# Context rows of the last three tiles of an output projection, behind the tokens of the last

### What does this kernel compute?

```python
# even layer, d_model 1024, 512 tokens (lat) and 256 context rows (ctx)
y_lat = concat([oa * silu(ag), ob * silu(bg)], -1) @ w_out
y_ctx = concat([oa_c * silu(c_ag), ob_c * silu(c_bg)], -1) @ w_out
x_lat = x_lat + g_l * y_lat
x_ctx = x_ctx + g_c * y_ctx
# odd layer: modulation, norm, first projections
sh_l, sc_l, g_l = split(silu(c) @ mod_w[1] + mod_b[1], 3)
h_lat = rms_norm(x_lat, norm_g[1]) * (1 + sc_l) + sh_l
h_ctx = rms_norm(x_ctx, norm_g[1]) * (1 + sc_c) + sh_c
cv, cgl, cg, dq, dk, dv, dg = split_cols(h_lat @ w_in, widths)   # u0 and u1 are cv and cgl
```

### Which lines change?

The context products of tiles 5, 6 and 7 of `wo2` are taken out of their tiles. The tokens of tiles 5, 6 and 7 follow each other; the context of tile 5 comes behind the tokens of tile 7, that of tile 6 behind the sums of squares, that of tile 7 behind the spread, where idle products stood (10 and 6). VectorE's context additions for these tiles stand behind the last token tile, behind the inverse, and behind the whole apply. The spread goes to bank 7 instead of 5. The late modulation chunks are loaded, weighed and multiplied earlier, and the weight chunks 1 to 3 of `u0` are rounded at other places of ScalarE's program.

```diff
@@ -146,6 +146,8 @@
 MOD_CHUNKS = 3 * D_MODEL // MOD_COLS
 
 MOD_LATE = 2 * D_MODEL // MOD_COLS
+
+WO2_SPLIT = 5
 
 
 def each(name, n, start=0):
@@ -402,7 +404,8 @@
                 round_after[job, u + n - 1] = n_chunks + c + 3
             else:
                 chunk_last.append((job, u + n - 1))
-                if not (job == "qA" and c >= 3 or job == "up" and (c < 3 or c == 43) or (job, c) in (("u0", 3), ("wo2", 7))):
+                if not (job == "qA" and c >= 3 or job == "up" and (c < 3 or c == 43) or (job, c) == ("u0", 3) or
+                        job == "wo2" and c >= WO2_SPLIT):
                     round_after[job, u] = n_chunks + c + 3 + (job in ("qA", "up", "wo2", "u0", "cg", "wo3"))
             u += n
         n_tiles[job] = u
@@ -449,7 +452,8 @@
     cols_set = signal("cols_set", range(n_groups))
     cond_turned = signal("cond_turned", [0])
 
-    last_x = signal("last_x", ["product", "added"])
+    late_product_x = signal("late_product_x", range(WO2_SPLIT, DT))
+    late_added_x = signal("late_added_x", range(WO2_SPLIT, DT))
     upper_rows = signal("upper_rows", ["added"])
     squared = signal("squared", [e for n in ("h2", "hx0", "layer", "c1") for e in each(n, DT)] + each("final", DT + 1))
     summed = signal("summed", [(n, t) for n in ("mix", "down", "layer", "c1", "final")
@@ -2838,7 +2842,7 @@
             if (job, u) == ("wo3", DT - 1):
                 act_last_out()
                 return
-            ACTE.wait_ge(*(last_x("added") if (job, u) == ("wo2", DT - 1) else freed_dve(job, u)))
+            ACTE.wait_ge(*(late_added_x(u) if job == "wo2" and u >= WO2_SPLIT else freed_dve(job, u)))
             if u == 0:
                 ACTE.wait_ge(*cleared(name))
             if u >= 2:
@@ -2877,6 +2881,14 @@
                                  ALU.mult, ALU.add).then_inc(
             *(freed_dve.by("wo3", DT - 1) if h else upper_rows.by("added")))
 
+    def dve_ctx_residual(u):
+        return DVE.scalar_tensor_tensor(cT[:, u, :], bank(4 + ring_bank("wo2", u), CTX), modT[:, 0, 16 + u, 1:2], cT[:, u, :],
+                                        ALU.mult, ALU.add)
+
+    def dve_late_ctx(u):
+        DVE.wait_ge(*tile_done("wo2", u))
+        dve_ctx_residual(u).then_inc(*freed_dve.by("wo2", u))
+
     def dve_residual(job, name, layer, ctx):
         def evict(u):
             if (job, u) == ("wo3", DT - 1):
@@ -2885,19 +2897,15 @@
                 dve_rows(DT - 2)
                 return
             b = ring_bank(job, u)
-            halves = (job, u) == ("wo2", DT - 1)
-            DVE.wait_ge(*(last_x("product") if halves else tile_done(job, u)))
+            late = job == "wo2" and u >= WO2_SPLIT
+            DVE.wait_ge(*(late_product_x(u) if late else tile_done(job, u)))
             new = bank(b), xT[:, u, :]
             if job == "wo3":
                 new = strips(new[0]), grid(new[1])
             ins = DVE.scalar_tensor_tensor(new[1], new[0], modT[:, layer, 16 + u, 0:1], new[1], ALU.mult, ALU.add)
-            if halves:
-                ins.then_inc(*last_x.by("added"))
-                DVE.wait_ge(*tile_done(job, u))
-            if ctx:
-                ins = DVE.scalar_tensor_tensor(cT[:, u, :], bank(4 + b, CTX), modT[:, layer, 16 + u, 1:2], cT[:, u, :],
-                                               ALU.mult, ALU.add)
-            ins.then_inc(*freed_dve.by(job, u))
+            if ctx and not late:
+                ins = dve_ctx_residual(u)
+            ins.then_inc(*(late_added_x.by(u) if late else freed_dve.by(job, u)))
             if u < DT - 1:
                 DVE.wait_ge(*squared(name, u))
                 dve_add_square(name, u)
@@ -2916,7 +2924,7 @@
             return self.t[p_, k_, self.start + s_.start:self.start + s_.stop]
 
 
-    LATE_WEIGHED, LATE_PRODUCT = {0: 0, 1: 2, 2: 4, 3: 6}, {2: 0, 4: 1, 6: 2, 7: 3}
+    LATE_WEIGHED, LATE_SET, LATE_PRODUCT = {0: 0, 1: 0, 2: 3, 3: 4}, {0: 3, 1: 4, 2: 5, 3: 6}, {2: 0, 3: 1, 4: 2, 5: 3}
 
     def late_product(u):
         if u in LATE_PRODUCT:
@@ -2944,18 +2952,24 @@
                     ins.then_inc(*tile_done.by("wo2", u))
         late_product(WO2_FIRST - 1)
         run(pe_gemm("wo2", [(Tail(ghi, CTX), Tail(glo, CTX), SEQ), (Tail(ghi, 0), Tail(glo, 0), CTX)],
-                    after_tile=late_product, first=WO2_FIRST, tiles=DT - 1))
-        c, b = first + DT - 1, ring_bank("wo2", DT - 1)
-        PE.wait_ge(*chunk_lo(c))
-        hi, lo = chunk_views(c)
-        wait_bank("wo2", DT - 1)
+                    after_tile=late_product, first=WO2_FIRST, tiles=WO2_SPLIT))
+        for u in range(WO2_SPLIT, DT):
+            PE.wait_ge(*chunk_lo(first + u))
+            hi, lo = chunk_views(first + u)
+            wait_bank("wo2", u)
+            for k in range(DT):
+                ins = mm3(bank(ring_bank("wo2", u)), hi[:, k], lo[:, k], ghi[:, k, CTX:], glo[:, k, CTX:], k == 0, k == DT - 1)
+            ins.then_inc(*late_product_x.by(u))
+            late_product(u)
+        pe_late_ctx(WO2_SPLIT)
+
+    def pe_late_ctx(u):
+
+        hi, lo = chunk_views(first_chunk["wo2"] + u)
         for k in range(DT):
-            ins = mm3(bank(b), hi[:, k], lo[:, k], ghi[:, k, CTX:], glo[:, k, CTX:], k == 0, k == DT - 1)
-        ins.then_inc(*last_x.by("product"))
-        late_product(DT - 1)
-        for k in range(DT):
-            ins = mm3(bank(b + 4, CTX), hi[:, k], lo[:, k], ghi[:, k, 0:CTX], glo[:, k, 0:CTX], k == 0, k == DT - 1)
-        ins.then_inc(*tile_done.by("wo2", DT - 1))
+            ins = mm3(bank(4 + ring_bank("wo2", u), CTX), hi[:, k], lo[:, k], ghi[:, k, 0:CTX], glo[:, k, 0:CTX], k == 0,
+                      k == DT - 1)
+        ins.then_inc(*tile_done.by("wo2", u))
 
     def act_even_out():
         ACTE.wait_ge(*p_attended("E", 23))
@@ -2972,14 +2986,14 @@
         dve_clear("layer")
         done = dve_residual("wo2", "layer", 0, True)
         for u in range(DT):
-            for m, at in LATE_WEIGHED.items():
-                if at == u:
-                    if m:
-                        dve_mod_set(1, MOD_LATE + m - 1)
+            for m in range(MOD_CHUNKS - MOD_LATE):
+                if LATE_SET[m] == u:
+                    dve_mod_set(1, MOD_LATE + m)
+            for m in range(MOD_CHUNKS - MOD_LATE):
+                if LATE_WEIGHED[m] == u:
                     dve_weigh(1, MOD_LATE + m)
-            if u == DT - 1:
-                dve_mod_set(1, MOD_CHUNKS - 1)
             next(done)
+        dve_late_ctx(WO2_SPLIT)
 
 
 
@@ -2997,14 +3011,11 @@
             ins = PE.matmul(bank(7, 1, b), asq["layer"][(DT - 1) % 2][:, b * P:(b + 1) * P], ones[:, 0:1], start=False,
                             stop=True, skip_group_check=True)
         ins.then_inc(*sqsum.by("hx1", DT - 1))
+        pe_late_ctx(WO2_SPLIT + 1)
+        pe_spread("hx1", 7)
+        pe_late_ctx(WO2_SPLIT + 2)
+        PE.wait_ge(*mod_set(1, MOD_CHUNKS - 1))
         views = [chunk_views(first_chunk["u0"] + u) for u in range(U0_FIRST)]
-        for u in range(U0_FIRST):
-            PE.wait_ge(*chunk_lo(first_chunk["u0"] + u))
-            wait_bank("u0", u)
-        pe_idle(10, views[0][0].rearrange("p k n -> p (k n)"), 0)
-        pe_spread("hx1", 5)
-        PE.wait_ge(*mod_set(1, MOD_CHUNKS - 1))
-        pe_idle(6, views[0][0].rearrange("p k n -> p (k n)"), 0)
 
         def u0_step(u, k):
             hi, lo = views[u]
@@ -3015,6 +3026,9 @@
         for k in range(5):
             PE.wait_ge(*n_lo("hx1", k))
             for u in range(U0_FIRST):
+                if k == 0:
+                    PE.wait_ge(*chunk_lo(first_chunk["u0"] + u))
+                    wait_bank("u0", u)
                 u0_step(u, k)
         for u in range(U0_FIRST):
             for k in range(5, DT):
@@ -3086,9 +3100,11 @@
         act_load_bias(1)
         ACTE.wait_ge(*product(1, MOD_CHUNKS - 1))
         ACTE.dma_start(nmask[:], a["t_near_mask"]).then_inc(near_landed, 16)
+        act_round(first_chunk["u0"] + 1)
         act_rms("hx1", False)
-        act_round(first_chunk["u0"] + 3)
-        act_apply("hx1", hhi, shift(1, 0))
+        act_round(first_chunk["u0"] + 2)
+        act_apply("hx1", hhi, shift(1, 0), lambda t: act_round(first_chunk["u0"] + 3) if t == 3 else None)
+        ACTE.wait_ge(*freed_dve("wo2", DT - 1))
         act_squares_summed("c1", cT)
         run(act_glu(0))
         act_rms("c1")
@@ -3115,7 +3131,9 @@
 
     def dve_odd_projections():
         dve_rstd("hx1")
-        dve_apply("hx1", xT, hhi, hlo, 5, modulated_gain(1, 0), shift(1, 0))
+        dve_late_ctx(WO2_SPLIT + 1)
+        dve_apply("hx1", xT, hhi, hlo, 7, modulated_gain(1, 0), shift(1, 0))
+        dve_late_ctx(WO2_SPLIT + 2)
         dve_squares_summed("c1")
         DVE.memset(uT[:, :, 0:PADC], 0.0)
         dve_step(DVE.memset(uT[:, :, PADC + SEQ:], 0.0))
@@ -3459,7 +3477,7 @@
         sp_inputs()
         mod_at = {first_chunk["q"] + 2 * m: (0, m) for m in range(MOD_CHUNKS)}
```

(2 more changed lines are left out.)

### Where does the old version spend its time?

One profiled execution on the slowest core, in us unless ns is written; L12 is line 12 of the kernel. 1 busy time (PEld: TensorE's weight loads), 2 busy tenths in 40 slices (PEclk: granted clock), 3 DMA queues, 4 the chain that ended last, 5 costly groups with the idle time before them and its releaser, 6 DMA issues.

```text
span 1714.1 us, 25835 instructions
## 1 busy us (share of the span) xinstructions
PE 1665.6 (97%) x10025; PEld 1372.0 (80%) x10025; DVE 981.5 (57%) x2012; ACT 736.7 (43%) x1477; POOL 650.2 (38%) x291
## 2 busy tenths in 40 slices
PE   8999999999999999999999999999999999999898
PEld 7889777788888878888878888877777888897776
DVE  4799565542223175555498043566666657985653
ACT  5222355552323354444423443265666235225643
POOL 3766322243334445444466512211113233522241
PEclk9999999999999999999999999999999999999999
DMA  8567212132224323333375312200000532221121
GB/s 247 148 180 197 80 55 62 47 114 86 62 86 141 108 58 105 94 97 99 100 223 148 114 59 62 59 26 26 14 26 2 144 118 83 84 74 44 44 74 50
DMA packets 255160, 156.09 MB, mean 91 GB/s; under 512 B 6017, under 2 KB 251070, under 8 KB 255038
## 3 DMA queue, kind: packets, MB, share of 16 engines
q1 hardware_dynamic: 252238, 147.78, 29.4%
q10 hardware_dynamic: 2800, 6.65, 1.1%
HBM read 152.32 MB, written 2.10 MB: 90 GB/s over the span
## 4 chain that ended last, share of the span: by engine, by line
PE 89%; DVE 5%; issue 2%; DMA 1%; ACT 1%; SPq 1%; POOL 1%; DVEq 0%; ACTq 0%
PE ps L814 72%; PE ps L2483 3%; PE ps L2534 2%; PE ps L2497 2%; PE ps L1597 1%; PE ps L1613 1%; DVE mod_sums L1544 1%; PE ps L1559 1%; DVE probsT L2624 1%; PE ps L1605 1%; SPq L1196 1%; POOL w_lo L784 1%; PE ps L2220 1%; DMA w_raw<-in_w_in 0%; PE ps L2270 0%
## 5 line engine op out<-in xcount | busy, mean ns | idle before, releaser
L784 POOL TENSOR_TENSOR w_lo<-w_raw,w_hi 128x1024 fp32r<-128x1024 f32 (+2 forms) x220 | 567.1, 2583 | 850.9 <-ACT w_hi L724 850.8
L814 PE MATMUL ps<-h_hi,w_lo 128*128 128x512 f32 x1088 | 439.8, 404 | 7.7 <-DVE h_lo L1133 2.1
L814 PE MATMUL ps<-h_hi,w_hi 128*128 128x512 f32 x1088 | 426.4, 392 | 0.0
L814 PE MATMUL ps<-h_lo,w_hi 128*128 128x512 f32 x1088 | 426.1, 392 | 0.0
L814 PEld LDWEIGHTS ps<-h_hi,w_lo 128*128 128x128 f32 x1088 | 205.7, 189 | 57.0 <-issue 4.8
L724 ACT ACTIVATE w_hi<-w_raw 128x1024 fp32r<-128x1024 f32 (+1 forms) x220 | 228.7, 1045 | 36.4 <-PE ps L814 20.1
L814 PEld LDWEIGHTS ps<-h_hi,w_hi 128*128 128x128 f32 x1088 | 205.5, 189 | 45.1
L814 PEld LDWEIGHTS ps<-h_lo,w_hi 128*128 128x128 f32 x1088 | 206.0, 189 | 41.9 <-issue 2.2
L1544 DVE SCALAR_TENSOR_TENSOR mod_sums<-mod_raw,small,mod_sums 128x256 f32<-128x256 f32 x154 | 99.6, 711 | 0.5
L2592 ACT ACTIVATE probs<-probs,small 128x512 f32<-128x512 f32 (+3 forms) x128 | 93.7, 732 | 12.7 <-DVE small L2608 11.7
L2624 DVE COPY probsT<-ps 128x256 f32<-128x256 f32 (+3 forms) x128 | 54.9, 429 | 68.1 <-PE ps L2497 68.1
(11 more groups left out here) (442 smaller groups left out, 3278.5 us busy)
## 6 DMA issues: line engine op xcount, KB each, us to landing
w_raw<-in_w_in SPq DMA_DIRECT2D x56, 512.0 KB, 5.2
mod_raw<-in_mod_w SPq DMA_DIRECT2D x24, 1024.0 KB, 5.7
w_raw<-in_w_up SPq DMA_DIRECT2D x44, 512.0 KB, 3.8
w_raw<-in_od_w_in SPq DMA_DIRECT2D x28, 512.0 KB, 3.7
w_raw<-in_ev_w_in SPq DMA_DIRECT2D x20, 512.0 KB, 3.8
w_raw<-in_w_down SPq DMA_DIRECT2D x16, 512.0 KB, 4.4
w_raw<-in_w_mem_kv SPq DMA_DIRECT2D x8, 512.0 KB, 3.8
w_raw<-in_w_attn_branch SPq DMA_DIRECT2D x8, 512.0 KB, 4.0
```

The source lines that it names most:

```text
L784: POOL.tensor_tensor(wlo[:, p, at:n], raw[:, p, at:n], f(whi[:, p, at:n]), ALU.subtract).then_inc(*chunk_lo.by(c))
L814: ins = PE.matmul(out, l, r, start=first and n == 0, stop=last and n == 2)
```

### How fast was the old version?

| | before |
|---|---|
| median of 3 runs, us | 1713.02 |
| lowest to highest, us | 1711.71 to 1715.14 |
| the profiled execution: its span, us | 1714.1 |
| mean granted TensorE clock | 0.991 |
| TensorE products busy | 1665.6 us, 97% |
| VectorE busy | 981.5 us, 57% |
| ScalarE busy | 736.7 us, 43% |
| GpSimd busy | 650.2 us, 38% |
| share of TensorE in the chain that ended last | 89% |

### What did the forecast say?

The prediction took TensorE's products to bound the kernel. It added 6.4 us for u0's later end and 2.5 us of clock to 1713, about 1722 us; it stated 1721.8 us, range 1717.5 to 1725.5.

### Faster or slower?

Slower: a run takes 0.56% more time than it did.

The kernel with the change takes 1726.18 us (median of 6 runs, 1717.97 to 1728.60); the kernel before, run beside it, takes 1713.91 us (6 runs, 1711.71 to 1716.53). The ratio is 1.0056, with a 95% interval of 1.0040 to 1.0073: slower by 9.6 us, between 6.9 and 12.5. The two medians lie 12.3 us apart; the six runs with the change are spread over 10.6 us.

A forecast was written before the change was run, and what follows sets the result against it.

The forecast's parts named there:

- The other 69 products: TensorE's products of u0 left after its first three: 0.234 us each, 16.2 us in all, ending at 1433.8.
- 6.4 us are lost: At u0's first three tiles: their products end at 1433.8 instead of 1427.4, clock loss not included.
- 2.5 us of clock: After TensorE's stop of some 12 us: lowered clock, counted as 2.5 us lost; an earlier case lost about 3.
- the 5.4 us: VectorE's apply starts at 1402.0, not 1407.39; gain kept if bank 1 does not hold TensorE; faster by over 0.2%: chance 0.06.

### Why was the prediction right?

The main cause of the slowdown: the change put VectorE's context addition of the output projection's tile 7 behind all eight tiles of the norm's apply, and TensorE may not write the bank of u0's second tile before that addition. TensorE did three products of u0, the first projection behind the norm, and then stood idle for 12.15 us. With TensorE waiting instead for tile 7's token addition, the last reader of that bank, and nothing else altered, the kernel was faster than before (ratio 0.9982); with that one addition put behind the apply in the kernel before, and of the rest only what this needs, it was slower by 1.0%.

The prediction forecast 1721.8 us, slower by 9; measured were 1726.18 us and a ratio of 1.0056, 9.6 us. The median lies 0.7 us above the stated range of 1717.5 to 1725.5; the ratio, applied to the 1713.02 us that the forecast started from, gives 1722.6, inside it. Point by point, with times counted in each trace from the first modulation product behind the output projection's third tile:

- *The sums of squares start 6 us earlier, since two context products of 2.99 us leave the path.* Right: they come 5.74 us earlier (37.79 us against 43.53).
- *The apply starts 0.6 us later after the sums, because the context products of a tile, 2.99 us, replace ten idle products of 2.42.* Right: 5.58 us against 5.04.
- *The apply and the addition end at about 1417.6, after 15.6 us.* Right in kind, 1.2 us too early (58.78 us from the modulation product against 59.95), because the two took 16.6 us. The 15.6 held 14.8 for the apply, 0.48 for the addition and a part of up to 0.6 for a weight rounding on ScalarE. What lengthened the apply was GpSimd's low half of that weight chunk, which ran beside VectorE's low half of tile 3 and made that 2.42 us long instead of 1.09. The prediction did not have this term. The rounding itself showed no cost: left where it was, with GpSimd's low half held back until the apply had ended, the apply took 15.25 us against 14.83 before, and 0.37 of the difference is the first low half, 1.47 us instead of 1.10.
- *The other 69 products follow, so that 6.4 us are lost before the clock is counted.* Right, somewhat small: the stretch from the modulation product to the sum of the context norm's squares, behind u0, grew by 9.40 us, and 7.5 remain when the slow restart is taken off; most of the 1.1 us between is the longer apply.
- *The stop costs 2.5 us of clock.* Right in kind, somewhat too much: after the stop nine products ran some 0.43 us apart instead of 0.23, at half clock (granted 0.50, 1.2 GHz), 1.9 us in all. With the stop filled by idle products the clock stayed at 1.00 and the stretch was 1.58 us shorter, so about five sixths of the loss are the waiting itself.
- *Without the stop the 5.4 us would stay, 1707.6 us.* This is the step that was too large. With TensorE waiting for the token addition the kernel took 1710.69 us and the stretch was only 3.45 us shorter than before, because u0's first three tiles then waited for the apply, and the apply had grown. With GpSimd's low half held back as well the stretch was 4.79 us shorter, and the time 0.9956 of before. Of the 0.6 us still missing, 0.2 is the apply's start (5.2 us earlier, not 5.4) and some 0.4 the longer first low half, with which u0 starts; no run moved that one.

VectorE's longer low halves fit a statement of the Trainium skill. Its page "GPSIMD Engine Reference" (Key points) says that GpSimd shares its SBUF interfaces with VectorE and contends with VectorE instructions that have two SBUF inputs. The trace agrees: the low half, which reads two tensors from SBUF, grew from 1.09 to 2.42 us beside GpSimd, and the scaling before it, which reads one from SBUF and one from PSUM, took 0.74 us beside GpSimd as it did elsewhere.

What stays open: why the six runs of the change lie between 1717.97 and 1728.60 us. Two had a mean granted clock of 0.991 and 0.992 and 1719.05 and 1717.97 us, four had 0.985 or 0.986 and 1725.5 us or more. The 1.9 us of slow restart are too little for that gap, and the kernel with the stop filled was spread over 6.4 us as well, at 0.990 to 0.993. Part of it can lie far from the change: in the traced run with the change (1725.51 us) the part behind the stretch took 282.5 us, with a granted clock of 0.83 and 0.85 from 1600 to 1620 and from 1620 to 1640 us; in the traced run with the stop filled (1720.1 us) it took 279.0 us, at 1.00 in both. There is no trace of one of the two short runs.

### What carries over to other kernels?

When an instruction that releases a buffer is moved behind other work, look up who takes that buffer next, not only who needs its result: here the result was wanted only after the apply, the bank at its start. A release should hang on the last read of that buffer alone; one release for the token and the context half of a tile tied a bank that was long free to the later half. Filling the wait with idle products kept the clock here (1.00) but won back only 1.58 of the 9.40 us.

### What did the runs show of the hardware?

- GpSimd's low half of one weight chunk (2.4 us by itself, 2.6 to 2.7 here) lengthened a VectorE instruction with two SBUF inputs from 1.1 to 2.4 us, by 1.3 us; moved out of the apply, it gave 1.34 us back in the stretch. VectorE's instruction began 1.03 us after GpSimd's and ended 0.83 us after it. A VectorE instruction of the same kind with one of its inputs in PSUM took 0.74 us beside GpSimd and without it.
- After TensorE had been idle for 12.15 us, its next nine products of 512 columns ran some 0.43 us apart, at a granted clock of 0.50, and later ones 0.23; with 50 idle products in that wait the clock stayed at 1.00 and all ran 0.23 apart.
